# Ring slots four and five issued behind the second half's tokens, gate pieces laid out anew over attention's units, scalings in w_out two groups later

### What is the reference?

```python
x = x + 0.5 * swiglu(rmsnorm(x), w_gate, w_up, w_down)        # width 2816
h = rmsnorm(x)
u = h @ w_in                       # pool channels | q | k | v, 512 each
y_pool = pool_mixer(u_pool) @ w_branch_pool      # trailing means over 2/4/8/16 tokens, per-group map
y_attn = chunk_attention(q, k, v, rel_bias) @ w_branch_attn   # 8 heads of 64, chunk 64, own + 8 earlier chunks
gates = sigmoid(h @ w_gate + b_gate)             # two gates of 1024
x = x + (gates[0] * y_pool + gates[1] * y_attn) @ w_out
x = x + 0.5 * swiglu(rmsnorm(x), ...)            # second FFN
return rmsnorm(x)
```

### Which lines change?

`load_first_a1` (the second half's tokens) is emitted ahead of the fourth slot's request, and the requests of slots four and five wait until the last of those token transfers has landed. The tables and the halo tile of the far norm (`xpa`) are requested behind slot five. In attention the gate pieces of a group of units, laid 1 (between the last two PVs of the group before), 2, 3, 1, 1 over the units, are laid 1 (before those two PVs), 2, 4, 1, 0; the first group starts with one piece in place of two. In w_out two empty steps are put ahead of the first half's scalings.

```diff
--- before.py
+++ after.py
@@ -326,8 +326,11 @@
             for kp in range(4):
                 P.op("sp", dma_fn(xs[:, 2 * kp:2 * kp + 2, 512:1024], xTv[:, 2 * kp:2 * kp + 2, 1024:1536]),
                      reads=[B_ring[0]], writes=[B_x[2 * kp][1], B_x[2 * kp + 1][1]], dma=f"xa{kp}")
+
+        def load_tables():
             P.op("sp", dma_fn(biasT[:].rearrange("p h q -> p (h q)"), btd), reads=[B_ring[4]], writes=[B_bias], dma="bia")
             P.op("sp", dma_fn(cct[:], ccd), writes=[B_cc], dma="ccs")
+            load_xp(512, "xpa")
 
         P.op("dve", lambda e: e.memset(epst[:], EPS), writes=[B_g32])
         P.op("dve", lambda e: e.memset(ones_bf[:], 1.0), writes=[B_ones])
@@ -348,7 +351,8 @@
                 P.op("pool", dma_fn(ring[:, i, 0:h], wst[:, o:o + h]), reads=[B_x[2][0]], writes=[B_head], dma="ringh")
                 P.op("pool", dma_fn(ring[:, i, h:n], wst[:, o + h:o + n]), writes=[B_ring[i]], dma=f"ring{i}")
             else:
-                P.op("pool", dma_fn(ring[:, i, 0:n], wst[:, o:o + n]), writes=[B_ring[i]], dma=f"ring{i}")
+                extra = [B_x[6][1]] if 4 <= nslot[0] <= RING_SLOTS else []
+                P.op("pool", dma_fn(ring[:, i, 0:n], wst[:, o:o + n]), reads=extra, writes=[B_ring[i]], dma=f"ring{i}")
             return i
 
         def tick():
@@ -513,7 +517,7 @@
             for kc in range(8):
                 norm_apply(xs_ap(kc, s), B_x[kc][s], hs_ap(kc, s), B_h[kc][s], kc, s, gcol)
 
-        def by_two(s, one, then=None):
+        def by_two(s, one, then=None, wait=0):
             def pair(k0):
                 one(k0)
                 one(k0 + 1)
@@ -521,13 +525,13 @@
                     then()
             items = [lambda k0=k0: pair(k0) for k0 in range(0, 8, 2)]
             if s == 0:
-                spread.extend(items)
+                spread.extend([lambda: None] * wait + items)
             else:
                 for it in items:
                     it()
 
-        def spread_xs(s, gcol):
-            by_two(s, lambda kc: norm_apply(xs_ap(kc, s), B_x[kc][s], hs_ap(kc, s), B_h[kc][s], kc, s, gcol))
+        def spread_xs(s, gcol, wait=0):
+            by_two(s, lambda kc: norm_apply(xs_ap(kc, s), B_x[kc][s], hs_ap(kc, s), B_h[kc][s], kc, s, gcol), None, wait)
 
         def fed_norm(s, lags, then, summed=True, quarters=False):
             st = {}
@@ -600,9 +604,13 @@
             tick()
 
         def ffn_up(f, subs, head=2, between=None, mid=None, loaded=None):
-            first = [(jp, load_slot(f"GU{f}_{jp}")) for jp in range(head if len(subs) > 1 else 0)]
+            first = []
+            for jp in range(head if len(subs) > 1 else 0):
+                if jp == 3 and loaded is not None:
+                    loaded()
+                first.append((jp, load_slot(f"GU{f}_{jp}")))
             if loaded is not None:
-                loaded()
+                load_tables()
             for s in subs:
                 for jp, sl in first:
                     gu(f, jp, s, sl)
@@ -979,13 +987,13 @@
             for i in range(0, n, 5):
                 last = i == n - 5
                 if not i:
-                    d(2)
+                    d(1)
                 issue_S(i)
                 tick()
                 if i:
                     issue_zero(i - 1)
+                    d(1)
                     issue_PV(i - 2)
-                    d(1)
                     issue_PV(i - 1)
                 issue_S(i + 1)
                 issue_zero(i)
@@ -995,7 +1003,7 @@
                 if divide:
                     divide.pop(0)()
                 issue_zero(i + 1)
-                d(5 if last else 3)
+                d(5 if last else 4)
                 issue_PV(i)
                 issue_S(i + 3)
                 issue_zero(i + 2)
@@ -1102,7 +1109,6 @@
 
         def loaded():
             load_first_a1()
-            load_xp(512, "xpa")
 
         def second_half(jp):
             if jp == 1:
@@ -1139,7 +1145,7 @@
             w_in_phase(mt)
             attention(mt)
             gates_phase(mt)
-            to_h3 = lambda s: spread_xs(s, G3)
+            to_h3 = lambda s: spread_xs(s, G3, 2)
             w_out_phase([fed_norm(s, [2, 1], to_h3, False) for s in range(2)])
             drain()
             handoff(mixer_bufs, flat(B_a) + B_xp)
```

### What did one profiled run look like?

One profiled execution on the slowest core, in us unless ns is written; L12 is line 12 of the kernel. 1 busy time (PEld: TensorE's weight loads), 2 busy tenths in 40 slices (PEclk: granted clock), 3 DMA queues, 4 the chain that ended last, 5 costly groups with the idle time before them and its releaser, 6 DMA issues.

```text
span 1544.4 us, 20165 instructions; the slowest of 8 cores (1539.2 to 1544.4 us)
## 1 busy us (share of the span) xinstructions
PE 1492.5 (97%) x7342; PEld 664.4 (43%) x7342; DVE 557.2 (36%) x912; ACT 454.4 (29%) x676; POOL 66.4 (4%) x129
## 2 busy tenths in 40 slices
PE   6799999999999999999999999999999999999997
PEld 2244444444443344444444444444433344444444
DVE  2223234312365565323245311224455464221124
ACT  3312211211337733312222311111356634111112
POOL 0000000000000000000000000000000000000000
PEclk9899999999999999999999999999999999999999
DMA  9673245999741243643264993345421433433323
GB/s 167 167 130 62 47 76 91 181 178 154 129 76 28 56 77 60 136 79 59 48 130 81 174 222 63 55 75 92 76 56 28 77 68 76 75 69 58 62 52 109
DMA packets 32480, 142.85 MB, mean 92 GB/s; under 512 B 2816, under 2 KB 5248, under 8 KB 21888
## 3 DMA queue, kind: packets, MB, share of 16 engines
q0 software_dynamic: 18000, 115.09, 43.0%
q1 hardware_dynamic: 14384, 26.48, 5.6%
HBM read 248.25 MB, written 8.39 MB: 166 GB/s over the span
## 4 chain that ended last, share of the span: by engine, by line
PE 89%; DVE 3%; DMA 3%; issue 2%; ACT 2%; DVEq 0%; SPq 0%; POOL 0%; ACTq 0%; POOLq 0%
PE ps L396 77%; PE ps L384 5%; PE ps L951 3%; DMA xs<-xT 2%; PE ps L865 2%; PE ps L913 1%; DMA ring<-wst 1%; DVE ps L921 1%; DVE hs L501 1%; PE ps L452 1%; PE ps L429 0%; DVE areg L966 0%; ACT L495 0%; DVE xs L649 0%; ACT rtmp L495 0%
## 5 line engine op out<-in xcount | busy, mean ns | idle before, releaser
L396 PE MATMUL ps<-hs,ring 128*128 128x512 bf16 x3672 | 807.4, 380 | 0.4 <-DMA ring<-wst 0.4
L396 PEld LDWEIGHTS ps<-hs,ring 128*128 128x128 bf16 x3672 | 360.5, 98 | 437.6 <-issue 8.4
L396 PE MATMUL ps<-areg,ring 128*128 128x512 bf16 (+1 forms) x2004 | 435.3, 372 | 4.0 <-ACT areg L837 4.0
L581 DVE TENSOR_TENSOR areg<-ftmp,ps 128x512 bf16<-128x512 f32 x198 | 135.8, 687 | 527.7 <-PE ps L396 494.5
L396 PEld LDWEIGHTS ps<-areg,ring 128*128 128x128 bf16 x2004 | 195.7, 98 | 225.2 <-issue 7.6
L579 ACT ACTIVATE ftmp<-ps 128x512 f32<-128x512 f32 x198 | 118.2, 597 | 511.9 <-PE ps L396 498.3
L318 POOL DMA_DIRECT2D ring<-wst x125 | 66.2, 531 | 1417.7 <-PE ps L396 1109.0
L595 DVE SCALAR_TENSOR_TENSOR xs<-ps,xs 128x512 f32<-128x512 f32 x69 | 47.6, 690 | 165.6 <-PE ps L396 139.3
L441 ACT ACTIVATE sqt<-xs 128x512 bf16<-128x512 f32 x56 | 35.3, 630 | 217.1 <-DVE xs L595 217.1
L501 DVE SCALAR_TENSOR_TENSOR hs<-xs,cvt,rtmp 128x512 bf16<-128x512 f32 x80 | 54.6, 746 | 44.4 <-ACT rtmp L497 44.4
L921 DVE TENSOR_TENSOR ps<-ps,biasT 128x512 f32<-128x512 f32 (+1 forms) x80 | 47.1, 590 | 60.0 <-PE ps L913 60.0
(11 more groups left out here) (85 smaller groups left out, 621.3 us busy)
## 6 DMA issues: line engine op xcount, KB each, us to landing
ring<-wst POOLq DMA_DIRECT2D x81, 1024.0 KB, 9.5
ring<-wst POOLq DMA_DIRECT2D x40, 704.0 KB, 7.5
xs<-xT SPq DMA_DIRECT2D x3, 2048.0 KB, 25.2
outT<-xs SPq DMA_DIRECT2D x12, 512.0 KB, 22.5
areg<-xT SPq DMA_DIRECT2D x3, 1536.0 KB, 12.0
xs<-xT SPq DMA_DIRECT2D x8, 512.0 KB, 14.4
outT<-xs SPq DMA_DIRECT2D x8, 256.0 KB, 2.2
ring<-wst POOLq DMA_DIRECT2D x2, 512.0 KB, 9.9
```

The lines of the kernel that those rows point to most:

```text
L396: ins = t.matmul(out_ap, l, r, start=(i == 0), stop=(i == n - 1))
L581: P.op("dve", (lambda e, bu=bu, ti=ti, j=j: e.tensor_tensor(out=a_ap(j, s), in0=ftmp[:, ti, :], in1=bank_ap(bu), op=ALU.mult)), reads=[B_t ...
```

### What were the times without the change?

| | |
|---|---|
| time, median of 3 runs | 1546.6 us (1544.82 to 1546.64) |
| profiled execution | 1545.97 us, span of its slowest core 1544.4 us |
| spans of the 8 cores | 1539.2 to 1544.4 us |
| TensorE matmul busy | 1492.5 us (97%) |
| VectorE / ScalarE busy | 557.2 us (36%) / 454.4 us (29%) |
| DMA from DRAM | 248.25 MB read, 142.85 MB moved |

### What happened to the run time?

Faster: a run takes 0.66% less time than it did.

The kernel after takes 1535.66 us (median; 1535.22 to 1536.21), the kernel before 1546.6 us. The ratio is 0.9934, 95% interval [0.9918, 0.9949]: 10.9 us less by the medians, 10.2 by the ratio.

The account below looks back on a forecast made before the run. TensorE, busy 97% of the span, was taken to set the end, so only waits in its own order count. Start 1.5, attention 5 and w_out 3 sum to 9.5 us less: 1537.5 us predicted, between 1533 and 1543.

Parts of the forecast that it names:

- Attention's gate pieces: Attention: the first PV of each unit group waits twelve times for the division, 6.4 us in all; 5 us come back.
- w_out: In w_out: two ones-matmul waits, 1.52 and 1.46 us, go when the scalings come two groups later; 3.0 us less.
- The start: Start of the kernel: TensorE's wait for tokens moves to slot four, ending near 50 us instead of 51.2; about 1.5 us less.
- The feared outcome: Start and attention: late slots, lower clock, new exponential waits; start costs some 8 us, about 1549 us; slower by over 0.2%: 0.05.

### Why was the prediction right in its time and wrong in one of its terms?

**The main cause.** Attention's gate pieces bring the largest share. Put on the kernel before alone, the new layout took 7.3 us off (ratio 0.9953 [0.9935, 0.9971]); taken out of the kernel after, it cost 5.2 us (1540.87 against 1535.66 us). The mechanism is the one that was forecast. At the end of a group of five units, the next group's first PV writes into the banks that the division still reads. It stood 0.53 us for the division twelve times, and the group took 8.97 us; with one more piece of two matmuls ahead of that PV and the gate's copy behind the division on VectorE, it takes 8.55 us. Twelve times 0.42 us are 5.0 us, the forecast 5. Each half of the layout was also run by itself: with the piece alone a group took 8.72 us, with the copy's place alone 8.71 us. Neither brings the whole; the forecast named both, but did not size them apart. The wait that the trace shows (0.53 us) is a little more than what its removal gave back (0.42).

**w_out.** The forecast was 3.0 us for two waits of 1.52 and 1.46 us, in which a ones-matmul stood behind scalings that stood for the norm's statistics ahead of an addition on VectorE. With the two empty steps alone the stretch from attention's end to the second FFN fell from 87.8 to 86.1 us in each of the two tiles, 3.4 us, and the kernel took 4.0 us less (ratio 0.9974 [0.9961, 0.9987]). The forecast was right; TensorE did not wait ahead of the second FFN, so the scalings still ended in time.

**The start: the term that failed.** The forecast was that the wait for the tokens turns into a wait for slot four, which ends about 1.5 us sooner, and that the kernel ends sooner by as much. The first half happened as told: with slots four and five held back, the second half's tokens landed in a median of 15.4 us from issue instead of 29.4, slots four and five were requested at 38.93 us on the slowest core (forecast: near 40), and its wait for slot four ended at 50.27 us (forecast 50), where the wait for the tokens had ended at 51.23 us. But the change of the start alone gave nothing (ratio 1.0004 [0.9993, 1.0015]).

The 1.5 us were worked out on one core, the slowest of one trace, and the eight cores do not start alike. With that change alone, four cores stood for slot four until about 46 us and four until 50.3 to 51.6 us. On an early core the slot was there 8.5 us after its request (37.30 to 45.76), on a late one 11.4 us after it (39.34 to 50.78), where the forecast had 10.3 us. The early cores gained 2 us and more, the late ones less than the noise, and the time is that of the slowest core. Even on the slowest core of the whole change little of the 1.4 us by which slot four's group began sooner was left (50.27 against 51.63 us): its sixteen matmuls took 6.25 us instead of 5.33, at a granted clock of 0.56 over that group instead of 0.66, and the second half's first group began only 0.4 us sooner (68.29 against 68.73 us). The wait was not removed but given a new name.

The Trainium skill ("DMA: Bandwidth & Descriptors", section "Queues, rings and completion order") says that each DMA engine takes turns between the queues that have work. The trace agrees: with two weight slots requested beside them the tokens took 29.4 us to land, with the slots held back 15.4 us.

**What the sum did not have: the clock.** Attention ends with three short waits of TensorE for ScalarE (1.24, 0.20 and 0.56 us). On some cores of the kernel before the granted clock falls in that place. Core 6 of before, windows view (length, busy us of each engine, granted clock, DMA share, GB/s) and timeline:

```profile
1205.00:1215.00 10.00, 8.00 (x44) 2.81 (x44) 1.95 (x6) 8.13 (x13) 0.53 (x1) 0.69 0.56 107
```

```profile
1207.25 0.38 PE L396 MATMUL ps<-areg,ring 128*128 128x512 bf16 x1 [1.24 <-ACT areg L837]
1207.83 0.38 PE L396 MATMUL ps<-areg,ring 128*128 128x512 bf16 x1 [0.20 <-ACT areg L837]
...
1209.33 0.58 PE L396 MATMUL ps<-areg,ring 128*128 128x512 bf16 x1 [0.56 <-ACT areg L837]
...
1213.19 3.11 PE L396 MATMUL ps<-hs,ring 128*128 128x512 bf16 x8
```

and core 0 of the same execution, which has the same three waits:

```profile
1205.00:1215.00 10.00, 7.95 (x55) 3.42 (x52) 1.65 (x6) 9.52 (x14) 0.53 (x1) 1.00 0.64 117
```

```profile
1206.87 0.38 PE L396 MATMUL ps<-areg,ring 128*128 128x512 bf16 x1 [1.24 <-ACT areg L837]
1207.45 0.38 PE L396 MATMUL ps<-areg,ring 128*128 128x512 bf16 x1 [0.20 <-ACT areg L837]
...
1208.94 0.38 PE L396 MATMUL ps<-areg,ring 128*128 128x512 bf16 x1 [0.56 <-ACT areg L837]
...
1211.34 1.89 PE L396 MATMUL ps<-hs,ring 128*128 128x512 bf16 x8
```

Core 6 runs at a granted clock of 0.69 (full and half speed, 2.4 and 1.2 GHz, mixed) and its next eight matmuls take 3.11 us instead of 1.89; core 0 stays at 1.00. Five of the eight cores of that execution, the slowest among them, took 76.0 to 76.2 us for the second attention instead of 74.8, and two of these five another 1.4 us in the stretch behind it. After the change one core of eight did (74.3 instead of 73.0 us, and 1.4 us behind it), and not the slowest. So the slowest core before lost 2.7 us there. That would account for the 2.3 and 0.6 us by which the single changes of attention and of w_out brought more than their stages show (7.3 against 5.0, 4.0 against 3.4).

The Trainium skill ("TensorE: Matmul & The Clock Gate", section "Wait — 56ns, not 53.3ns?") gives 426.7 ns between starts of 512-column matmuls at the lower clock and 215.7 ns at the full one. The eight matmuls of core 0 agree with the second (1.72 us from their start at 1211.34 to the next group's at 1213.06, 215 ns each).

What decides whether a core's clock falls is not settled. Cores with a mean granted clock below 0.994: 59 of 112 before; 0 of 24 with attention's layout alone; 8 of 40 with w_out alone; 20 of 56 with the start alone; 2 of 32 with the whole change. That looked as if the denser attention prevented it. But in the kernel after with attention put back only 2 of 56 cores were below 0.994, and with the copy's place alone 5 of 8 in one execution. So it is not attention's waits by themselves; whether the moment at which a core arrives there decides was not tried. The count is rough, since the mean also holds what the start cost (a granted clock of 0.74 to 0.91 from 40 to 50 us on the eight cores of the kernel before). Nor is the drop tied to the second attention: with the pieces alone the first attention took 74.5 to 74.9 us instead of 73.4 to 73.5 on five cores of eight, with the copy's place alone 74.4 to 74.8 instead of 73.6 on seven, with attention put back 75.8 to 75.9 instead of 74.8 to 74.9 on two, each with a granted clock of 0.89 at its end (520 to 535 us) where the others had 1.00.

**The sum.** Forecast 9.5 us, 1537.5 us; measured 10.9 us, 1535.66 us. The three ratios of the parts multiply to 0.9931, the whole is 0.9934, so nothing is missing beyond the intervals. Between the slowest core of before and that of after, 10.4 us apart, 0.4 us lie ahead of the second half's first group, 2.2 and 1.7 us in the first attention and the stretch behind it, 3.1 and 3.1 us in the second; of these last, 2.7 us are the clock. So what the start did not bring was made up by what the slowest core no longer lost to the clock, and that was luck: it stood nowhere in the forecast. The feared outcome, late slots and new waits for exponentials at a cost of some 8 us, did not come: the start alone cost at most 2.3 us by its interval, and the list of waits after has no new wait for an exponential (0.5 us of one group of scores, 0.7 before).

### What carries over to other kernels?

A wait that ends on an engine in order can often be filled from both sides: put independent work ahead of the waiting instruction on the one engine, and take what can come later out of the way of its releaser on the other; the two gains together were 0.43 us of a group where each alone gave 0.25. Reordering loads moves a wait for one of them to a wait for the next; before it is counted, look at when every core, the latest above all, gets the transfer that is now last. Where the metric is the slowest core, a gain on half of the cores is none.

### What did the runs show of the hardware?

A transfer's time to land differed between cores in one execution: 8.5 us for slot four on core 6, 11.4 us on core 5, from requests 2 us apart. In all eight traced executions the four cores that ended the start late were one of each pair 0 and 1, 2 and 3, 4 and 5, 6 and 7. Four token transfers of 512 KB took a median of 29.4 us to land beside two weight slots of 1 MB, and 15.4 us with those held back. The granted clock fell to 0.69 over 10 us of one core after three waits of which none was above 1.24 us, while another core with the same three waits stayed at 1.00.
